# Two output gate tiles per layer moved into seven-product form, two value tiles moved into the mixer

## What was changed

The gate tiles o0 and o1 of each layer become block product tiles behind k1 (`NQK` 6), and value tiles 2 and 3 become the first two tiles of the mixer's filler, in units of two token tiles. The q, k and o tiles now follow value tiles 0 and 1 directly. The activation sums, their high and low parts and the first tile's operands are put in another order on VectorE and ScalarE; in layer 0 they are interleaved with the first tile. The work for the gates of the recurrences (`hooks`) moves between the six tiles. Of the blocks of the filler, of `take_unit`, of ScalarE's start and of VectorE's start only the new lines are shown.

```diff
--- before.py
+++ after.py
-PVAL, PQK, PO, POUT = 0, 2, 4, 6
-NQK = 4
+PVAL, PQK, PO, POUT = 0, 1, 4, 6
+NQK = 6
...
-    out = [("q", 0, 0), ("k", 0, 0), ("q", 1, 0), ("k", 1, 0)]
+    out = [("q", 0, 0), ("k", 0, 0), ("q", 1, 0), ("k", 1, 0), ("o", 0, 0), ("o", 1, 0)]
...
-T_ORDER = ((3, 1, 2, 4), (2, 4, 1, 3))
+T_ORDER = ((2, 1, 3, 4), (2, 4, 1, 3))
...
-M_FILL = ((8, 8, 8, 4, 4, 8, 8, 0, 8, 8, 8, 24),) * 3 + ((8, 8, 8, 4, 10, 10, 0, 0, 0, 0, 0, 0),)
+M_FILL = ((16, 16, 16, 8, 8, 16, 16, 0, 8, 8, 8, 24),) * 2 + ((8, 8, 8, 4, 4, 8, 8, 0, 8, 8, 8, 24),
+                                                            (8, 8, 8, 4, 10, 10, 0, 0, 0, 0, 0, 0))
+FIRST_UNIT = (0, 3, 6, 10)
+UNITS = (3, 3, 4, 4)
...
             kind, i, _ = FT[t]
+            if kind == "o":
+                return o_gate[:, 2 * i + g % 2, halves[g // 2]]
             return (q_of if kind == "q" else k_of)[2 * i + g % 2][:, halves[g // 2]]
...
+            def mixer_filler(q0):
 
 
                 at = [0]
+
+                def tile_start(h):
+                    pe.wait_ge(w_lo_ready, 2 * (q0 + PO) + h + 1)
+                    if h == 0:
+                        pe.wait_ge(taken[1], 4 * (q0 + PO))
+                    else:
+                        pe.wait_ge(taken[(h - 1) % 2], 4 * (q0 + PO + (h - 1) // 2 + 1))
+
+                def value_step(h, step):
+
+                    t, step = divmod(step, 3 * KC)
+                    k, part = divmod(step, 3)
+                    if step == 0 and t == 0:
+                        tile_start(h)
+                    elif step == 0 and t % 2 == 0:
+                        pe.wait_ge(taken[h], 4 * (q0 + PO) + t // 2)
+                    out = bank[GATE_BANK][:, t % 2 * W:(t % 2 + 1) * W]
+                    x = (h_lo if part == 1 else h_hi)[:, k, t * P:(t + 1) * P]
+                    last = mm(out, x, (w_lo if part == 2 else w_hi)[0][:, k, :], step == 0, step == 3 * KC - 1, True)
+                    if step == 3 * KC - 1 and t % 2:
+                        last.then_inc(mm_done[h], 2 if t == TT - 1 else 1)
+
+                def gate_step(h, step):
+
+                    g, step = divmod(step, 3 * KC)
+                    k, part = divmod(step, 3)
+                    if step == 0 and g == 0:
+                        tile_start(h)
+                    elif step == 0:
+                        pe.wait_ge(taken[h % 2], 4 * (q0 + PO + 1) + g)
+                    cs = slice(g % 2 * P, (g % 2 + 1) * P)
+                    w = (w_lo if part == 2 else w_hi)[0][:, k, cs]
+                    x = (h_lo if part == 1 else h_hi)[:, k, halves[g // 2]]
+                    last = mm(bank[GATE_BANK][:, 0:HT], w, x, step == 0, step == 3 * KC - 1)
+                    if step == 3 * KC - 1:
+                        last.then_inc(mm_done[h % 2], 1)
 
                 def fill(n):
                     for _ in range(n):
+                        if at[0] < 6 * TT * KC:
+                            value_step(*divmod(at[0], 3 * TT * KC))
+                        else:
+                            h, step = divmod(at[0] - 6 * TT * KC, 12 * KC)
+                            gate_step(2 + h, step)
                         at[0] += 1
 
                 return fill
...
-                    fill(24)
+                    fill(48 if h < 2 else 24)
...
-                value_tile(q0 + PVAL + 1, 0)
-                if L == 1:
-                    for half in range(2):
-                        pe.wait_ge(z_taken, half + 1)
-                        logit(0, 1, half, 3 + 4 * half)
-                value_tile(q0 + PVAL + 1, 1)
-                if L == 1:
-                    for half in range(2):
-                        pe.wait_ge(z_taken, 3 + half)
-                        logit(1, 0, half, LOGIT_BANK[1][0][half])
                 for t in range(NQK):
                     fast_tile(L, t)
+                    if L == 1 and t == 0:
+                        for half in range(2):
+                            pe.wait_ge(z_taken, half + 1)
+                            logit(0, 1, half, 3 + 4 * half)
                     if L == 1 and t == 1:
+                        for half in range(2):
+                            pe.wait_ge(z_taken, 3 + half)
+                            logit(1, 0, half, LOGIT_BANK[1][0][half])
+                    if L == 1 and t == 3:
                         for half in range(2):
                             pe.wait_ge(z_taken, 5 + half)
                             logit(1, 1, half, LOGIT_BANK[1][1][half])
-                    if L == 0 and t == 1:
+                    if L == 0 and t == 4:
 
...
+            def take_unit(L, h, g):
+
+                q = PAIRS * L + PO + h // 2
+                if h < 2:
+                    act.wait_ge(mm_done[h], 4 * q + (1, 2, 4)[g])
+                    nc.scalar.copy(v_all[:, 2 + h, 2 * g:2 * g + 2, 0:DV],
+                                   bank[GATE_BANK][:, :].rearrange("p (t n) -> p t n", t=2)
+                                   ).then_inc(taken[h], 2 if g == 2 else 1)
+                    return
+                src = take(q, h % 2, g, GATE_BANK)
...
                 act.wait_ge(p_done, 6 * u + 1)
-                if t == 0:
+                if L == 1 and t == 0:
                     act.wait_ge(mix_lo, 4 * L + T_ORDER[L].index(1) + 1)
+                if L == 1 and t == 3:
+                    act.wait_ge(scanned, 2 * TT)
                 nc.scalar.mul(qk_dst(t, 0), a, scale).then_inc(p_copied, 1)
-                if t == 0:
+                if t == 0 and L == 0:
+                    fast_high(0, 0, 2)
+                    mix_high(0, 1)
+                    fast_high(0, 0, 3)
+                    mix_high(0, 3)
+                    fast_high(0, 0, 4)
+                elif t == 0:
                     for j in range(3, 7):
                         fast_high(L, 0, j)
-                if more:
+                if more and (L or t):
                     fast_high(L, t + 1, 0)
                     fast_high(L, t + 1, 1)
                 act.wait_ge(p_done, 6 * u + 3)
-                if t == 0:
+                if L == 1 and t == 0:
                     act.wait_ge(mix_lo, 4 * L + 4)
                 nc.scalar.mul(qk_dst(t, 2), a, scale).then_inc(p_copied, 1)
+                if t == 0 and L == 0:
+                    fast_high(0, 0, 5)
+                    mix_high(0, 4)
+                    fast_high(0, 0, 6)
+                    fast_high(0, 1, 0)
+                    fast_high(0, 1, 1)
                 if more:
                     fast_high(L, t + 1, 2)
                 act.wait_ge(p_done, 6 * u + 4)
...
                 if L == 0:
+                    take_values(0)
+                    fast_high(0, 0, 0)
+                    fast_high(0, 0, 1)
+                    take_values(1)
+                    mix_high(0, 2)
                 else:
+                    take_values(0, (0,))
                     act.wait_ge(a2_loaded, 16 * 8)
                     act.wait_ge(gw_lo, 3)
                     nc.scalar.copy(w_a2[:, :, :], w_a2_raw[:, :, :]).then_inc(a2_split, 1)
                     mix_high(1, 2)
+                    take_values(0, (1, 2))
                     mix_high(1, 4)
                     mix_high(1, 1)
                     mix_high(1, 3)
+                    fast_high(1, 0, 0)
+                    fast_high(1, 0, 1)
+                    take_values(1)
+                    fast_high(1, 0, 2)
                     log_exp_table()
+
+                def first_soft():
+                    softplus(0, 0, soft_first)
+
+                def other_soft():
+                    softplus(0, 1, soft_first)
+
+                def first_exponentials():
                     exponentials(0, 0)
 
+                def second_soft():
+                    softplus(1, 0, qe[:, 1, 0, :])
+
+                def later_exponentials():
                     exponentials(0, 1)
 
+                def first_gate():
                     split_gate(L, 0)
 
+                hooks = (first_soft, other_soft, first_exponentials, later_exponentials, second_soft, first_gate) if L else \
+                    (gate_soft, None, None, None, gate_floor, first_gate)
                 for t in range(NQK):
                     qk_work(L, t, hooks[t])
...
+                if L == 0:
+                    mix_sum_of(0, 1)
+                    mix_sum_of(0, 2)
+                    fast_low(0, 0, 0)
+                    fast_low(0, 0, 1)
+                    mix_sum_of(0, 3)
+                    fast_sums(0, 0)
+                    mix_low(0, 2)
+                    fast_low(0, 0, 2)
+                    mix_low(0, 1)
+                    fast_low(0, 0, 3)
+                    fourth_sum(0, 0)
+                    mix_low(0, 3)
+                    fast_low(0, 0, 4)
+                    mix_sum_of(0, 4)
+                    fast_low(0, 0, 5)
+                    mix_low(0, 4)
+                    fast_low(0, 0, 6)
+                    gates_taken(0, 1)
```

(142 more changed lines are left out.)

110 lines of the change are left out of this document (27 added, 83 removed).

## The program it belongs to

```python
proj = h @ w_in                       # h: tokens x 1024
q, k, v, o, gt = jnp.split(proj, ...) # widths 512, 512, 1024, 1024, 16 (layer 1: two ranks of 16 in gt's place)
hs = mixer(q, k, v, gates)            # two directions, 4 heads, dk 128, dv 256
y = _merge_heads(_rmsnorm(hs)) * sigmoid(o)   # silu(o) in layer 1
x = x + y @ w_out
x = x + (silu(h2 @ w_g) * (h2 @ w_u)) @ w_down
```

## Baseline

| what | before |
|---|---|
| time, median of 3 (lowest to highest) | 1717.58 us (1717.35 to 1717.63) |
| the profiled execution: time, span | 1717.45 us, 1715.7 us |
| TensorE busy (PE) | 1683.1 us, 98% |
| VectorE busy (DVE) | 1242.5 us, 72% |
| ScalarE busy (ACT) | 861.3 us, 50% |
| chain that ended last | PE 84%, DVE 10%, ACT 2% |
| granted TensorE clock | 1.00 |
| layer 0, 120 to 150 us: PE, DVE, ACT busy | 30.00, 13.75, 10.27 us |
| layer 1, 950 to 980 us: PE, DVE, ACT busy | 30.00, 25.91, 15.37 us |

### Its profile

The page is one execution under the profiler, slowest core; times in us unless marked ns, Lnnn a source line. Parts: engine busy times, 40 slices in busy tenths (PEclk is TensorE's granted clock), DMA queues, the critical chain, the costliest instruction groups (busy, mean ns, idle before and its releaser), DMA issues.

```text
span 1715.7 us, 26493 instructions
## 1 busy us (share of the span) xinstructions
PE 1683.1 (98%) x9930; PEld 1646.8 (96%) x9930; DVE 1242.5 (72%) x2267; ACT 861.3 (50%) x1631; POOL 196.0 (11%) x229
## 2 busy tenths in 40 slices
PE   7999999999999999999999999999999999999998
PEld 7999888999999999999999999999999999999998
DVE  6754555358789898989485867532888888888875
ACT  5433556234455555555453547741545555555553
POOL 4000121430000000000210024344000000000003
PEclk9999999999999999999999999999999999999999
DMA  5311001501213121312331200141021221212122
GB/s 174 124 50 50 25 25 50 175 13 63 98 37 104 45 87 50 99 50 87 93 123 50 74 25 26 50 152 51 19 99 62 83 65 63 86 62 87 59 65 86
DMA packets 109005, 123.82 MB, mean 72 GB/s; under 512 B 4752, under 2 KB 105168, under 8 KB 108624
## 3 DMA queue, kind: packets, MB, share of 16 engines
q1 hardware_dynamic: 107824, 122.07, 21.7%
q10 hardware_dynamic: 1056, 0.07, 0.0%
HBM read 112.69 MB, written 9.44 MB: 71 GB/s over the span
## 4 chain that ended last, share of the span: by engine, by line
PE 84%; DVE 10%; ACT 2%; issue 2%; DMA 1%; POOL 0%; SPq 0%; DVEq 0%; ACTq 0%; POOLq 0%
PE bank L559 83%; DVE xT L1956 3%; DVE w_lo L1907 2%; DVE raw L1892 1%; DVE s_tmp L1895 1%; DVE s_tmp L1889 1%; DMA raw<-in_mlstm_w_out_dram 1%; ACT u_five L1313 0%; DVE w_lo L1865 0%; DVE w_lo L1871 0%; DMA xs<-in_x_prompt_dram 0%; DVE h_lo L2162 0%; ACT w_hi L1211 0%; ACT w_hi L1220 0%; PE bank L1199 0%
## 5 line engine op out<-in xcount | busy, mean ns | idle before, releaser
L559 PE MATMUL bank<-y_parts,w_hi 128*128 128x384 f32 x1920 | 494.2, 338 | 2.7 <-DVE w_lo L1865 1.0
L559 PE MATMUL bank<-h_hi,w_hi 128*128 128x384 f32 x1120 | 383.2, 342 | 4.9 <-DVE w_lo L1871 1.8
L559 PE MATMUL bank<-h_lo,w_hi 128*128 128x384 f32 x1120 | 378.5, 338 | 0.0
L559 PE MATMUL bank<-h_hi,w_lo 128*128 128x384 f32 x1120 | 378.1, 338 | 0.0
L559 PEld LDWEIGHTS bank<-y_parts,w_hi 128*128 128x128 f32 x1920 | 346.7, 188 | 6.1 <-DVE w_lo L1865 1.4
L559 PE MATMUL bank<-y_parts,w_lo 128*128 128x384 f32 x960 | 323.0, 336 | 0.0
L1254 ACT CAST w_hi<-raw 128x512 fp32r<-128x512 f32 (+1 forms) x400 | 212.8, 535 | 149.0 <-PE bank L559 148.8
L1907 DVE TENSOR_TENSOR w_lo<-raw,w_hi 128x512 fp32r<-128x512 f32 (+1 forms) x400 | 229.2, 582 | 74.7 <-ACT w_hi L1254 73.3
L559 PEld LDWEIGHTS bank<-h_hi,w_hi 128*128 128x128 f32 x1120 | 210.5, 188 | 11.0 <-DVE w_lo L1871 3.0
L559 PEld LDWEIGHTS bank<-h_lo,w_hi 128*128 128x128 f32 x1120 | 210.6, 188 | 1.2 <-issue 0.2
L559 PEld LDWEIGHTS bank<-h_hi,w_lo 128*128 128x128 f32 x1120 | 210.5, 188 | 0.6
(11 more groups left out here) (295 smaller groups left out, 2825.0 us busy)
## 6 DMA issues: line engine op xcount, KB each, us to landing
raw<-in_ffn_w_gu_dram SPq DMA_DIRECT2D x44, 1024.0 KB, 5.0
raw<-in_ffn_w_down_dram SPq DMA_DIRECT2D x40, 512.0 KB, 3.4
raw<-in_gla_w_in_dram SPq DMA_DIRECT2D x12, 1024.0 KB, 5.3
raw<-in_mlstm_w_in_dram SPq DMA_DIRECT2D x11, 1024.0 KB, 5.5
x_keep<-xT SPq DMA_DIRECT2D x2, 3072.0 KB, 9.7
xT<-x_keep SPq DMA_DIRECT2D x8, 768.0 KB, 6.2
raw<-in_mlstm_w_out_dram SPq DMA_DIRECT2D x4, 1024.0 KB, 7.1
raw<-in_gla_w_out_dram SPq DMA_DIRECT2D x4, 1024.0 KB, 6.8
```

The costliest lines, as they stand in the source:

```text
L559: return nc.tensor.matmul(out, lhsT, rhs, start=start, stop=stop, skip_group_check=chained)
```

## On the chip

Run time went up by 0.58%.

The kernel after the change takes 1727.7 us (median of 4 runs, 1726.27 to 1728.15) against 1717.46 us before: a ratio of 1.0058, with a 95% interval of 1.0042 to 1.0074. It is 10.2 us slower; the forecast was 3.3 us slower, with 1725.5 us as the upper end. All times here are medians of fast executions; one of the ten runs of the kernel with both changes of order took 2065.96 us at a granted clock of 0.75 and is left out.

What follows compares the result with a forecast made beforehand. The prediction took TensorE to bound the kernel at the change. A net loss of 4.5 us in layer 0 and a net gain of 1.5 in layer 1 made about 3 us slower: 1720.8 us, between 1715.5 and 1725.5.

Steps and rivals of the forecast that it cites:

- The saving: TensorE, both layers: value and gate tiles swap free; two gate tiles in seven products save 4.2 us per layer, 8.4 in all.
- The wait in layer 0: Layer 0's first product tile: VectorE's chain of about 17.3 us starts near 62.7 us; sixth product near 81.4 instead of 73.2.
- the price of the wait: Layer 0: late sixth product, and the seventh losing about another 0.5 us, cost roughly 8.7 us, a net loss of 4.5.
- the cost of the order of logits and scans: Layer 1: gate logits and scans between the tiles' remainders cost about 2 to 3 us of waits, a net gain of 1.5.
- layer 1's mixer: Mixers of both layers: they keep their matmul time.
- The strongest way to the other side: Layer 0's VectorE chain hidden except some 4 us, layer 1 hides everything: 4 us faster, 1713.5 us; faster by over 0.2%: 0.11.

Runs made afterwards that it cites:

- both changes of order: Kernel after the change, with layer 0's activation sums and remainders ahead of the first weight sums and layer 1's logits and scans later on VectorE: 1713.81 us.

## Review

### Why the prediction was wrong in its size

The change is slower because of order, not because of work. It takes away 8.4 us of TensorE time and loses 18 to 19 us, nearly all of it ahead of the two mixers: 11.6 us in layer 0, which should have reached its mixer 4.2 us earlier and reached it 7.4 us later, and 6 us in layer 1. With the order of ScalarE's and VectorE's work changed there, one group of gate logits multiplied a tile later, and the moved tiles left where the change puts them, the kernel took 1710.4 us, 7.3 us less than before the change.

The forecast's terms add up to 3.0 us slower; the profiled execution was 10.7 us slower. Of the 7.7 us between them 2.9 lie in layer 0, 3.3 in layer 1 ahead of its mixer, 0.6 in that mixer and 0.9 at the end.

**The saving was counted right.** The forecast said that value and gate tiles cost the same in the filler (16.8 us each) and that two gate tiles in seven products save 4.2 us per layer. With the waits removed ahead of the mixers, layer 0's output projection began 4.2 us earlier than before, and layer 1's stretch up to its scores was 4.3 us shorter. The mixer of layer 0 kept its length; that of layer 1 grew by 0.6 us, which the forecast had as zero.

**The wait in layer 0 was seen and sized right.** The forecast said that the opening (the norm with value tiles 0 and 1) ends near 62.7 us (its own figures give 62.9, and 63.0 was measured), that VectorE's chain of sums and remainders can begin only then, that ScalarE's third copy of a result of the first tile stands behind the chain, and that the sixth of that tile's seven products, which needs the copy, would start near 81.4 us. It started at 82.06 us, after a wait of 6.8 us. Before the change two value tiles of 16.8 us each ran between the opening and the first such tile; without them the order of VectorE's work decides. VectorE stood idle for 7.1 us up to the end of the opening, with the remainders behind it in its order. With the sums and remainders formed before the opening ends, the kernel took 1715.45 us in place of 1727.7, and TensorE no longer waited there. With only ScalarE's copy put earlier, the kernel still took 1726.0 us, and the wait stood in front of the seventh product instead, which shows that VectorE's order sets it.

**The first step that failed is the price of the wait: the clock was left out.** The forecast took 8.7 us for layer 0's loss, as if TensorE came back from the gap at full speed. In the 6.8 us gap the granted clock fell to 0.50 and stayed there for some 5.4 us of matmuls behind it. With matmuls of no use in the gap and the same work around it, the clock stayed at 1.00 and layer 0 was 2.5 us shorter. So layer 0 lost 11.6 us, some 9 of them in waits, as forecast, and 2.3 to 2.5 by the clock. The Trainium skill, page "TensorE: Matmul & The Clock Gate", Part 1, says that the throttled level is the default and that activity releases it; the trace agrees, with 0.50 in the gap and 1.00 some 5 us after work began again.

**The second, and the larger, is layer 1, where the cost of the order of logits and scans was put too low.** The forecast counted 2 to 3 us of waits and a net gain of 1.5 us. The stretch from the layer's first matmul to its mixer became 1.75 us longer, a loss of nearly 6 us. The trace names 3.7 us of waits (1.8 behind the third copy, 1.6 behind an add, 0.3 behind the first copy), and the clock explains 1.4 us (the same waits with the clock at 1.00 took 134.0 in place of 135.4 us). The remaining 0.8 us is what three stops cost beyond their idle time: in the run with the clock at 1.00 the starts of the matmuls on either side of them lie 0.62, 2.15 and 1.97 us apart, where 0.175 is usual, and the starts just behind each stop lose some 0.1 us more. That is 4.5 us with the 3.7 of idle time in it. With logits and scans later in VectorE's order the kernel took 1724.9 us instead of 1727.7. The last waits went when the second head's logits were multiplied a tile later and two pieces of ScalarE's work moved; then the stretch had its full gain.

**The rest is small.** 0.6 us in layer 1's mixer and, in the profiled runs, 0.9 us between VectorE's last operation and the end, which is 5.2 us in some kernels' runs and 6.0 to 6.3 in others; neither was tried, and their causes stay open. The strongest way to the other side that the forecast named (some 4 us of the chain in layer 0 left uncovered, nothing lost in layer 1) was to give 1713.5 us. With the sums formed early in layer 0 and the logits and scans later in layer 1 the kernel took 1713.8 us, but that the numbers meet is chance: there layer 0 lost nothing and layer 1 nearly 4 us.

### What to carry to other kernels

Work that is taken from a busy engine is also cover for the engines that prepare its next operands: before a tile is moved away, list what the others did while it ran, and find the point before which that work cannot start. When a wait is named after one instruction, move only that instruction and see whether the wait moves to the next one; if so, as here, look at the order of the engine that it now waits for. A gap on TensorE costs more than its length when the granted clock falls in it (here 2.3 to 2.5 us on top of 6.8), so the windows after a gap belong to its price.

### What was not expected of the hardware

The clock fell in layer 0's gaps of 6.8 and 5.1 us, and after a short wait only in some runs. In layer 1 the same wait of 1.8 us brought the granted clock down to 0.57 over 4 us in the kernel after and to 0.61 in the kernel with layer 0's start in another order, but left it at 1.00 in the kernel whose gap in layer 0 was filled with matmuls and in the one with ScalarE's third copy put earlier. The wait of 1.6 us, some 20 us later, brought it down in none of the four. The stretch of the kernel after, in windows (stretch, its length, then busy us and number of instructions of PE, PEld, DVE, ACT and POOL, granted clock, DMA share, GB/s):

```profile
926.00:930.00 4.00, 2.19 (x14) 1.87 (x12) 3.93 (x7) 1.16 (x3) 0.00 (x0) 1.00 0.74 249
930.00:934.00 4.00, 4.00 (x14) 4.00 (x15) 3.67 (x7) 2.92 (x5) 0.00 (x0) 0.57 0.00 0
```

And that of the kernel with the copy put earlier, whose waits there are the same:

```profile
926.00:930.00 4.00, 2.19 (x13) 1.87 (x12) 3.93 (x8) 1.80 (x4) 0.00 (x0) 1.00 0.65 226
930.00:934.00 4.00, 4.00 (x24) 3.79 (x23) 3.74 (x7) 2.48 (x5) 0.00 (x0) 1.00 0.00 0
```

Up to 930 us both have the same 2.19 us of TensorE work in 4 us; then one does 14 matmuls in 4 us and the other 24. The four runs of the kernel after fit this: three had a mean clock of 0.995 and 1727.6 to 1728.2 us, one had 0.997 and 1726.3 us. The Trainium skill, page "TensorE: Matmul & The Clock Gate", Part 1, says that the window of the activity monitor behind the clock is not reset when a kernel starts, so that the number of slow matmuls differs between runs of one kernel; that agrees with these runs but is not shown by them to be the cause.
